# Feed-forward layers of a two-layer GLA and retention step, from direct tile products to 2x2 block products in Strassen's form

## The chip, the cores and the metric

The kernel runs on one core of one Trainium2 chip. The metric is device time in microseconds (us), the median of the runs shown. The engines are named as in the profile: PE is TensorE (PEld its weight loads), DVE is VectorE, ACT is ScalarE, POOL is GpSimd, SP is the engine that issues most transfers.

## What is computed

The reference runs 520 tokens (512 of a prompt and 8 of a decode batch) through two trunk layers of width 1024. Layer 0 mixes with a gated linear recurrence and a pooling mixer, layer 1 with retention. After each mixer comes the part that is changed here:

```python
def rms_norm(x, gain=None):
    x32 = x.astype(jnp.float32)
    y = x32 * lax.rsqrt(jnp.mean(x32 * x32, axis=-1, keepdims=True) + EPS)
    if gain is not None:
        y = y * gain.astype(jnp.float32)
    return y.astype(x.dtype)

def swiglu(h, w_gate, w_up, w_down):
    return (jax.nn.silu(h @ w_gate) * (h @ w_up)) @ w_down
...
        x = x + y
        x = x + swiglu(rms_norm(x, norm_ffn[i]), w_ffn_gate[i], w_ffn_up[i], w_ffn_down[i])
```

The hidden width is 2816, which is 22 tiles of 128. A final norm follows layer 1. All data are float32.

## The kernel before

Activations lie transposed: 128 channels on the partitions, 520 tokens along the free dimension, in two halves of 260. A float32 product is made from three reduced-precision ones (**three passes**): weights and activations are each split into a high part (the value rounded to fp32r) and a low part (the remainder), and high x high, high x low and low x high are summed in PSUM. `product` (line 1350, matmuls recorded at line 1361) does that for one output tile: for each of its k-tiles, three passes by two token halves, a matmul of 128 rows by 260 columns each.

Weights come in chunks of 1 MB (2048 columns of float32) into two buffers `raw`. ScalarE writes the high part (`hi`, line 351), VectorE the low part as `raw - whi` (`lo`, line 706). Both have two buffers, so that a chunk is split while the one before it is multiplied.

`ffn(l)` is written out per engine (ScalarE line 465, VectorE 937, TensorE 1607). Its first layer runs over 22 tiles n, each one weight chunk, a gate tile and an up tile (16 k-tile products, 96 matmuls). VectorE takes both from PSUM and scales them with the token's 1/rms (`taken`, line 722, with `rstd`), ScalarE applies silu, VectorE multiplies (line 958) and both write the high and low part of the hidden tile (lines 480 and 961). All 22 hidden tiles are kept. The second layer runs over 8 output tiles of 22 k-tiles (132 matmuls each), with chunks of 1408 columns, and adds to the residual `x` (`residual`, line 926).

The sum of squares for the next norm is made by GpSimd, tile by tile (`squares`, line 1223: `sq = x*x` at 1236, `acc += sq` at 1238), while the down tiles are finished; ones-vector matmuls add it over partitions (`norm_sum`, at the fifth k-tile of the first product behind the norm), and `norm_spread` spreads 1/rms over partitions at its eighth. GpSimd has no other work in the feed-forward layers. The last down tile of layer 1 (line 1862) is computed one token half after the other, and the sums and spreads of the final norm for the first part of the tokens (`y_sum`, `y_spread`, lines 1835 and 1847, `Y_AFTER`) lie between its matmuls, so that VectorE writes that part of y meanwhile (line 1214).

Each engine runs its own program in order; what orders them are semaphores. Loops over n are hardware loops (`Fori`).

Of the kernel before, what the change touches and what calls it, by code (L numbers as in the profile page):

```python
# [24 lines left out]
F32 = mybir.dt.float32  # L25
F32R = mybir.dt.float32r
ACT = mybir.ActivationFunctionType
ALU = mybir.AluOpType
# [11 lines left out]
W_FULL, W_HALF, W_DOWN = 2048, 1024, 11 * P  # L40
# [4 lines left out]
N_E, N_EO, N_F, N_D, N_OI, N_OO = 8, 4, FT, 16, 24, 8  # L45
C_E = 0
C_EO = C_E + N_E
C_F = [C_EO + N_EO, 0]
C_D = [C_F[0] + N_F, 0]
C_OI = C_D[0] + N_D  # L50
C_OO = C_OI + N_OI
C_F[1] = C_OO + N_OO
C_D[1] = C_F[1] + N_F

# [5 lines left out]
M_F = [M_EO + 8, 0]  # L60
M_D = [M_F[0] + 2 * FT, 0]
M_OI = M_D[0] + 8
M_OO = M_OI + 48
M_F[1] = M_OO + 8
M_D[1] = M_F[1] + 2 * FT

OO_ORDER = [8, 9, 10, 11, 4, 5, 0, 1, 2, 3, 6, 7, 12, 13, 14, 15]

Y_DVE, Y_POOL, Y_STORES = (0, 1, 2, 3, 4, 7), (5, 6), ((0, 1), (5, 6), (2, 3), (4, 7))
Y_AFTER = (4, 9)  # L70
# [11 lines left out]
def build(nc, io):  # L82
    at = nc.alloc_sbuf_tensor_at
    cursor = [16544]
# [7 lines left out]
    raw = [fixed(f"raw{i}", [P, W_FULL], F32) for i in range(2)]  # L92
    whi = [fixed(f"whi{i}", [P, W_FULL], F32R) for i in range(2)]
    wlo = [fixed(f"wlo{i}", [P, W_FULL], F32R) for i in range(2)]
    X_OFF = cursor[0]
    x = fixed("x", [P, KT, T], F32)
    h = [fixed("h_hi", [P, KT, T], F32R), fixed("h_lo", [P, KT, T], F32R)]
# [3 lines left out]
    PROB_AT = [sum(NP_ - P * i for i in range(j)) for j in range(BLK + 1)]  # L101
    osq = [sq, t0, rs, acc]
    qbuf = [sq, acc]
    RS_OFF = cursor[0] - 5 * ((TB + 31) // 32 * 32)
    ident = fixed("ident", [P, P], F32)
# [5 lines left out]
    R, TOP = cursor[0], 229344  # L111

    def region(name, shape, dt, off):

        size = int(np.prod(shape[1:])) * 4
        assert R + off + size <= TOP, (name, R + off + size - TOP)
        return at(name, shape, dt, offset=R + off), off + size


    hid_hi, o = region("hid_hi", [P, FT, T], F32R, 0)  # L120
    hid_lo, o = region("hid_lo", [P, FT, T], F32R, o)
# [31 lines left out]

    o32, oh = region("o32", [P, 16, T], F32, 0)
# [30 lines left out]
    with ExitStack() as ctx:  # L185
# [3 lines left out]
        ps = [ctx.enter_context(nc.psum_tensor(f"ps{i}", [P, 2, 512], F32)) for i in range(2)]  # L189
        ax = [ctx.enter_context(nc.psum_tensor(f"ax{i}", [P, 512], F32)) for i in range(4)]  # L190
# [5 lines left out]
        s_mm, s_out, s_half = sem("mtile_done"), sem("mtile_taken"), sem("half_mtile_done")  # L196
# [3 lines left out]
        s_reset, s_wgb, s_gsl, s_poolw, s_pbuf, s_invc = [sem(n + "_loaded") for n in  # L200
# [60 lines left out]
        def two(t):  # L261
            return t[:].rearrange("p (b n) -> p b n", b=2)
# [1695 lines left out]
```

## Time and profile before

| | |
|---|---|
| median of 3 runs | 1503.48 us (1501.36 to 1503.54) |
| span of the profiled execution, first to last instruction | 1500.0 us; its own time is given by this span alone |
| TensorE busy, matmuls | 1469.1 us (98%), 11754 |
| VectorE busy | 728.8 us (49%) |
| ScalarE busy | 475.5 us (32%) |
| GpSimd busy | 208.4 us (14%) |
| weights and other data read from memory | 140.46 MB, 110 GB/s over the span with what is written |

A profile page comes from one execution. Busy times of an engine are the union of its instructions; a matmul's own duration (some 283 ns) overlaps those of its neighbours, so that its cost in a stream is read from the number of matmuls in a stretch of time. A line can be that of a helper, which then stands for all its calls.

### The profile page before, as it was taken

The page shows a single profiled execution, that of the slowest core. Times are in us where ns is not written, and L with a number is a line of the kernel's source. Part 1 is how long each engine was busy: PE and PEld are TensorE (multiplying, and loading weights), DVE is VectorE, ACT ScalarE, POOL GpSimd, SP SyncE. Part 2 cuts the span into 40 slices and gives each one's busy share as a digit, 9 for nine tenths or more (in the row PEclk, how much of TensorE's full clock was granted, in tenths as well). Part 3 has the DMA queues.
Part 4 walks back from the last instruction along what each step waited for, and adds up shares of the span by engine and source line. Part 5 has one row for each costly group of instructions (what it writes and reads, how often), then busy time and mean ns, then how long its engine had stood idle before and what let it go on. Part 6 is the DMA issues. An engine that isn't in the chain of part 4 may idle for free.

```text
span 1500.0 us, 28016 instructions
## 1 busy us (share of the span) xinstructions
PE 1469.1 (98%) x11754; PEld 1426.6 (95%) x11754; DVE 728.8 (49%) x867; ACT 475.5 (32%) x547; POOL 208.4 (14%) x209
## 2 busy tenths in 40 slices
PE   6999999999999999999999999989999999999997
PEld 5989999999999999988989989979999999999997
DVE  6564544444443333465574773875444444443223
ACT  3432232222222212254263362463222222221111
POOL 6011130000000112014013041041210000000221
PEclk9999999999999999999999999999999999999998
DMA  6212122222222222555254263333222222222221
GB/s 236 85 61 93 54 88 85 84 97 99 84 75 77 95 97 90 219 175 183 85 204 154 98 232 111 140 140 142 85 99 99 84 84 98 97 66 78 96 97 57
DMA packets 32230, 165.84 MB, mean 111 GB/s; under 512 B 3904, under 2 KB 6224, under 8 KB 20400
## 3 DMA queue, kind: packets, MB, share of 16 engines
q1 hardware_dynamic: 21792, 126.90, 24.3%
q0 software_dynamic: 10384, 38.16, 7.1%
q8 instruction: 40, 0.66, 0.2%
q14 instruction: 14, 0.11, 0.0%
HBM read 140.46 MB, written 24.59 MB: 110 GB/s over the span
## 4 chain that ended last, share of the span: by engine, by line
PE 95%; DVE 2%; ACT 1%; POOL 1%; issue 0%; DMA 0%; DVEq 0%; SPq 0%; ACTq 0%; POOLq 0%
PE ps L1361 83%; PE ax L1722 2%; PE ax L1731 1%; PE ax L1704 1%; PE ps L1862 1%; PE ax L1651 1%; PE ax L1743 1%; PE ax L1379 1%; PE ax L1387 1%; DVE h_lo L711 1%; PE ax L1689 0%; PE ax L1530 0%; POOL acc L1233 0%; PE ax L1499 0%; DMA x<-in_x 0%
## 5 line engine op out<-in xcount | busy, mean ns | idle before, releaser
L1361 PE MATMUL ps<-h_hi,whi 128*128 128x260 f32 x2432 | 496.8, 285 | 1.3 <-DVE wlo L731 1.3
L1361 PE MATMUL ps<-h_hi,wlo 128*128 128x260 f32 x2432 | 491.1, 284 | 0.0
L1361 PE MATMUL ps<-h_lo,whi 128*128 128x260 f32 x2432 | 490.1, 283 | 0.0
L1361 PEld LDWEIGHTS ps<-h_hi,whi 128*128 128x128 f32 x2432 | 376.4, 189 | 8.0 <-issue 4.9
L1361 PEld LDWEIGHTS ps<-h_hi,wlo 128*128 128x128 f32 x2432 | 375.9, 189 | 0.0
L1361 PEld LDWEIGHTS ps<-h_lo,whi 128*128 128x128 f32 x2432 | 375.4, 189 | 0.0
L351 ACT ACTIVATE whi<-raw 128x2048 fp32r<-128x2048 f32 (+1 forms) x119 | 210.6, 1770 | 490.4 <-PE ps L1361 481.9
L706 DVE TENSOR_TENSOR wlo<-raw,whi 128x2048 fp32r<-128x2048 f32 (+1 forms) x119 | 255.5, 2147 | 128.9 <-ACT whi L351 128.7
L722 DVE TENSOR_TENSOR t<-ps,rstd 128x520 f32<-128x520 f32 x108 | 75.5, 699 | 274.8 <-PE ps L1361 269.1
L1361 PE MATMUL ps<-hid_hi,whi 128*128 128x260 f32 x660 | 133.2, 283 | 0.0
L1361 PE MATMUL ps<-hid_hi,wlo 128*128 128x260 f32 x660 | 132.7, 282 | 0.0
L1361 PE MATMUL ps<-hid_lo,whi 128*128 128x260 f32 x660 | 132.6, 282 | 0.0
L1361 PEld LDWEIGHTS ps<-hid_lo,whi 128*128 128x128 f32 x660 | 101.9, 188 | 0.0
L1361 PEld LDWEIGHTS ps<-hid_hi,wlo 128*128 128x128 f32 x660 | 101.7, 188 | 0.0
L1361 PEld LDWEIGHTS ps<-hid_hi,whi 128*128 128x128 f32 x660 | 101.6, 188 | 0.0
L1229 POOL TENSOR_TENSOR acc<-x 128x520 f32<-128x520 f32 x5 | 5.8, 1162 | 593.2 <-DVE x L722 538.9
L476 ACT ACTIVATE t<-t 128x520 f32<-128x520 f32 x44 | 28.2, 640 | 171.9 <-DVE t L722 171.9
L722 DVE TENSOR_TENSOR x<-ps,x 128x520 f32 (+1 forms) x31 | 21.7, 699 | 120.6 <-PE ps L1361 120.4
L1236 POOL TENSOR_TENSOR sq<-x 128x520 f32<-128x520 f32 x32 | 35.7, 1114 | 242.2 <-DVE x L722 241.5
L360 ACT ACTIVATE h_hi<-x,vec 128x520 fp32r<-128x520 f32 (+1 forms) x32 | 22.7, 726 | 126.5 <-DVE x L722 124.9
L1238 POOL TENSOR_TENSOR acc<-acc,sq 128x520 f32<-128x520 f32 x32 | 61.0, 1907 | 2.5
L1361 PE MATMUL ps<-o_hi,whi 128*128 128x260 f32 x256 | 52.7, 288 | 6.6 <-issue 2.9
(260 smaller groups left out, 1587.6 us busy)
## 6 DMA issues: line engine op xcount, KB each, us to landing
raw<-in_w_f SPq DMA_DIRECT2D x44, 1024.0 KB, 4.7
raw<-in_w_oi SPq DMA_DIRECT2D x24, 1024.0 KB, 4.7
raw<-in_w_d SPq DMA_DIRECT2D x32, 704.0 KB, 4.0
sring<-in_ret_in POOLq DMA_DIRECT2D x32, 512.0 KB, 4.8
out_ret_s<-sring POOLq DMA_DIRECT2D x32, 512.0 KB, 3.0
raw<-in_w_e SPq DMA_DIRECT2D x8, 1024.0 KB, 4.7
raw<-in_w_oo SPq DMA_DIRECT2D x8, 1024.0 KB, 4.7
raw<-in_w_eo SPq DMA_DIRECT2D x4, 1024.0 KB, 4.7
```

The lines of the kernel that those rows point to most:

```text
L351: act.activation(whi[slot][:, 0:size], raw[slot][:, 0:size], ACT.Copy).then_inc(s_whi, 1)
L360: act.activation(flat(h[0], m), flat(x, m), ACT.Copy, scale=gain(n, m)).then_inc(s_hhi, 1)
L476: act.activation(t1[:], t0[:], ACT.Silu).then_inc(s_sg, 1)
L706: dve.tensor_tensor(wlo[slot][:, 0:size], raw[slot][:, 0:size], whi[slot][:, 0:size].bitcast(F32), ALU.subtract).then_inc(s_wlo, 1)
L711: dve.scalar_tensor_tensor(out=flat(h[1], m), in0=flat(x, m), scalar=gain(n, m), in1=flat(h[0], m).bitcast(F32), op0=ALU.mult, op1=ALU.sub ...
L722: dve.tensor_tensor(out, ps[par][:, :, 0:HT], two(rstd) if other is None else other, op).then_inc(s_out, 1)
L1236: pool.tensor_tensor(sq[:], x[:, m, :], x[:, m, :], ALU.mult).then_inc(s_sq, 1)
L1238: pool.tensor_tensor(acc[:], acc[:], sq[:], ALU.add).then_inc(s_acc, 1)
L1361: ins = pe.matmul(dst[t], lhs(a, kw), rhs[b][:, kx, HT * t:HT * t + HT], start=(first and n == 0 and q == 0), stop=(last and n == len(ks_) ...
L1379: ins = pe.matmul(ax[3][:, col + i:col + i + 1], src[:, a:a + P], ones[:, 0:1], start=True, stop=True)
L1387: ins = pe.matmul(dst, rr[:, rcol + i:rcol + i + 1].to_broadcast([P, P]), ident[:, c:c + n], start=True, stop=True)
L1722: ins = pe.matmul(ax[q % 2][:, P * j:NP_], v[:, j, P * q:P * q + P], p_[:, PROB_AT[j]:PROB_AT[j + 1]], start=(j == 0 and n == 0), stop=(j ...
```

## The change

Both feed-forward layers are made from products of 2x2 blocks. One block row is a pair of k-tiles, one block column a pair of output tiles or the two token halves, and seven products stand for eight (Strassen's form with shared sums, as Winograd gave it). The three-pass scheme stays. For that:

- The first three gate and up tiles of a layer are computed as before (`plain`, with `rstd` applied behind). The other 19 tiles and the down layer are made of **units**: one step per hidden tile n (gate and up are the two output tiles of a block) or per pair of down tiles. A unit has seven products with four k-pairs each (three in the first down part), three passes, one token half of 260 columns: 84 (63) matmuls.
- The units need sums of weight blocks: four sums of 512 columns a step, made by **GpSimd** from the loaded chunk (`weight_sums`). ScalarE and VectorE split the seven blocks (four groups A to D of one or two blocks, 3584 columns a step) into high and low parts, each with a single buffer that is filled again as soon as its products are done.
- The activations need sums too, seven blocks for a pair of tiles: for h before the units (`h_sums`), for the hidden tiles as they come (`hid_after`); GpSimd adds, ScalarE and VectorE split. So h is multiplied with gain and 1/rms beforehand (`normed`, VectorE).
- The output of a unit is put together by ScalarE (copies of two products), VectorE (`added`, `outputs`) and GpSimd (`last_output`).
- The hidden layer is no longer kept whole: the down layer runs in three parts (hidden tiles 0 to 5, 6 to 13, 14 to 21), each added to `x`, between the gate and up steps.
- The squares for the next norm are made by ScalarE and summed by GpSimd; the sums and spreads of the final norm come behind the last unit.
- The first chunk of the retention projection goes into a buffer of its own, the loops of the layers are unrolled, buffers and semaphores are rearranged.

The diff, cut to its core:

```diff
+N_PLAIN = 3
+PARTS = ((0, 6), (6, 14), (14, 22))
+STEPS = [("g", n) for n in range(7)] + [("d", 0, j) for j in range(4)] + [("g", n) for n in range(7, 15)] \
+    + [("d", 1, j) for j in range(4)] + [("g", n) for n in range(15, 22)] + [("d", 2, j) for j in range(4)]
+PRODUCT_GROUP = {"a11": "A", "S2": "A", "S1": "B", "S3": "C", "a22": "C", "a12": "D", "S4": "D"}
+ORDER = ("a11", "S2", "S1", "S3", "a12", "a22", "S4")
+ORDER_LATE = ("a11", "S1", "a12", "S4", "S2", "S3", "a22")
+LATE = STEP_OF["d", 2, 0]
...
 GpSimd
+                def weight_sums(s, names):
...
+                        if s > N_PLAIN:
+                            pool.wait_ge(f_wlo, weights_done(l, s - 1, {"S1": "B", "S2": "A", "S3": "C", "S4": "D"}[name]))
...
+                        pool.tensor_tensor(wsum[:, SUM_AT[name], 0:n], wsum[:, source_of(s, one), 0:n],
+                                           wsum[:, source_of(s, other), 0:n], ALU.add).then_inc(f_ws, 1)
...
+                def last_output(s):
+                    pool.wait_ge(f_vw, unit_of(l, s) + 1)
...
+                    pool.tensor_tensor(yb[:, 2, :], vw[:, 1, :], vw[:, 0, :], ALU.add).then_inc(f_c22, 1)
...
+                for s in range(N_PLAIN, N_S):
...
+                        weight_sums(s + 1, ("S3", "S4"))
+                    if STEPS[s - 1][0] == "g" and s != LATE:
+                        hid_after(STEPS[s - 1][1])
+                    last_output(s)
+                    if s + 2 < N_S:
+                        weight_sums(s + 2, ("S1", "S2"))
...
+                            add_squares(m)
...
 VectorE
+                for s in range(N_PLAIN, N_S):
...
+                        hidden(s - 1)
...
+                        ffn_lo(l, s + 1, "A")
+                    added(s)
+                    if s != LATE:
+                        if more:
+                            ffn_lo(l, s + 1, "B")
+                        if before[0] == "g":
+                            hid_after(before[1])
...
+                    if more:
+                        ffn_lo(l, s + 1, "C")
+                    outputs(s)
+                    if step[0] == "d":
+                        other_halves(s)
+                    if more and s != LATE:
+                        ffn_lo(l, s + 1, "D")
...
+                    dve.tensor_tensor(vw[:], big[s % 2][:, 1:3, 0:HT], c2[:], ALU.add).then_inc(f_vw, 1)
...
+                    dve.tensor_tensor(yb[:, 0:2, :], big[s % 2][:, 0:2, 0:HT],
+                                      vw[:, 1:2, :].to_broadcast([P, 2, HT]), ALU.add).then_inc(f_cc, 1)
...
+                    dve.tensor_tensor(hb[:, n % 2], yb[:, 1:3, :], sg[:], ALU.mult).then_inc(f_h, 1)
...
 TensorE
+                def unit(s):
...
+                    for i, name in enumerate(order_of(s)):
+                        operand, bank = PRODUCTS[name]
+                        pe.wait_ge(f_wlo, weights_done(l, s, PRODUCT_GROUP[name]))
...
+                        if name == "a12":
+                            pe.wait_ge(f_cp, 2 * k + 1)
+                        if name == "S4":
+                            pe.wait_ge(f_cp, 2 * k + 2)
+                        if name == "a22":
+                            pe.wait_ge(f_vw, k + 1)
...
+                        for p_, slot in enumerate(slots):
+                            for q, (a, b) in enumerate(((0, 0), (0, 1), (1, 0))):
...
+                                ins = pe.matmul(big[s % 2][:, bank, 0:HT],
+                                                (fwhi, fwlo)[a][:, slot_of(s, name), P * p_:P * p_ + P],
+                                                (high, low)[b][:, slot, operand, :], start=(opens and p_ == 0 and q == 0),
+                                                stop=end, skip_group_check=True)
+                        ins.then_inc(f_p, 1)
...
-                    if t == 1 and n == Y_AFTER[0]:
-                        y_sum(0)
-                    if t == 1 and n == Y_AFTER[1]:
-                        y_spread(0)
-                ins.then_inc((s_half, s_mm)[t], 1)
+            y_sum(0)
+            y_spread(0)
             y_sum(1)
             y_spread(1)
```

In a step, ScalarE splits the four groups of the next step as its products come free, copies two products out of PSUM, and applies silu in two halves. `hid_after` is, for a pair of hidden tiles, four GpSimd sums of 260 columns and four splits on VectorE of 260, 260, 520 and 780 columns. `h_sums` does the same for a pair of k-tiles of h (splits of 260, 520 and 1040 columns). SP's loads keep their size of 1 MB a step (0.75 MB in the first down part) and wait until the step two before is split.

## Rows read from the trace of the kernel before

**Rows 1.** The page: busy time of each engine, and the chain that ended last.

```profile
PE 1469.1 (98%) x11754; PEld 1426.6 (95%) x11754; DVE 728.8 (49%) x867; ACT 475.5 (32%) x547; POOL 208.4 (14%) x209
...
PE 95%; DVE 2%; ACT 1%; POOL 1%; issue 0%; DMA 0%; DVEq 0%; SPq 0%; ACTq 0%; POOLq 0%
```

**Rows 2.** Windows: stretch (us), its length, busy time (instructions), clock, DMA.

```profile
core 0: us, PE busy (x) PEld busy (x) DVE busy (x) ACT busy (x) POOL busy (x), PEclk, DMA share, GB/s
...
249.00:470.00 221.00, 221.00 (x1843) 221.00 (x1842) 95.73 (x97) 59.43 (x58) 0.00 (x0) 1.00 0.25 86
470.00:595.00 125.00, 125.00 (x1043) 125.00 (x1042) 43.24 (x32) 26.32 (x24) 15.74 (x13) 1.00 0.27 92
1480.00:1500.00 20.00, 10.33 (x87) 10.07 (x85) 8.20 (x16) 1.36 (x5) 3.48 (x4) 0.79 0.31 107
```

**Rows 3.** Groups by form: weight splits on ScalarE; count, busy us, mean ns.

```profile
L351 ACT ACTIVATE whi<-raw 128x2048 fp32r<-128x2048 f32 x87 | 166.6, 1914 | 347.4 <-PE ps L1361 338.8 <-DMA raw<-in_w_oi 7.7 <-DMA raw<-in_w_e 0.8
...
L351 ACT ACTIVATE whi<-raw 128x1408 fp32r<-128x1408 f32 x32 | 44.1, 1378 | 143.0 <-PE ps L1361 143.0
```

**Rows 4.** Timeline of VectorE, undisturbed: two weight splits and two PSUM reads.

```profile
477.96 1.63 DVE L706 TENSOR_TENSOR wlo<-raw,whi 128x1408 fp32r<-128x1408 f32 x1 [5.61 <-ACT whi L351]
...
1119.70 2.29 DVE L706 TENSOR_TENSOR wlo<-raw,whi 128x2048 fp32r<-128x2048 f32 x1 [0.58 <-ACT whi L351]
...
734.55 0.70 DVE L1069 TENSOR_TENSOR t<-ps,cs 128x520 f32<-128x520 f32 x1 [3.82 <-PE ps L1361]
735.17 0.69 DVE L1070 TENSOR_TENSOR t<-ps,cs 128x520 f32<-128x520 f32 x1
```

**Rows 5.** Timeline of VectorE and GpSimd where both read two SBUF tensors, 1036 to 1053.

```profile
1037.10 1.88 DVE L711 SCALAR_TENSOR_TENSOR h_lo<-x,vec,h_hi  x1 [1.20 <-ACT h_hi L360]
...
1037.11 1.32 POOL L1238 TENSOR_TENSOR acc<-acc,sq 128x520 f32<-128x520 f32 x1
...
1048.46 2.29 DVE L706 TENSOR_TENSOR wlo<-raw,whi 128x2048 fp32r<-128x2048 f32 x1 [1.14 <-ACT whi L351]
...
1048.54 3.38 POOL L1238 TENSOR_TENSOR acc<-acc,sq 128x520 f32<-128x520 f32 x1
```

**Rows 6.** The same two engines, both always supplied, 7 to 20.

```profile
7.54 12.30 DVE L711 SCALAR_TENSOR_TENSOR h_lo<-x,vec,h_hi 128x520 fp32r<-128x520 f32 x8 [0.20 <-ACT h_hi L360]
...
11.57 1.33 POOL L1236 TENSOR_TENSOR sq<-x 128x520 f32<-128x520 f32 x1
12.98 1.63 POOL L1238 TENSOR_TENSOR acc<-acc,sq 128x520 f32<-128x520 f32 x1
14.76 1.33 POOL L1236 TENSOR_TENSOR sq<-x 128x520 f32<-128x520 f32 x1
```

**Rows 7.** The same two engines, VectorE reading one operand from PSUM, 688 to 691.

```profile
688.65 1.41 DVE L1011 SCALAR_TENSOR_TENSOR sring<-ax,ks,sring 128x512 f32<-128x512 f32 x2 [1.98 <-PE ax L1743]
689.97 0.98 DVE L1025 TENSOR_TENSOR tl<-acc,th 128x512 fp32r<-128x512 f32 x1
...
689.11 1.29 POOL L1285 TENSOR_TENSOR t<-t,t 128x512 f32<-128x512 f32 x1
```

**Rows 8.** Timeline around the start of the first feed-forward layer: ScalarE and VectorE.

```profile
212.38 0.70 DVE L722 TENSOR_TENSOR x<-ps,x 128x520 f32<-128x520 f32 x1 [3.38 <-PE ps L1361]
...
221.06 0.17 ACT L367 ACTIVATE rstd<-ax 128x8 f32<-128x8 f32 x1
```

**Rows 9.** Timeline of VectorE at the end, and the chain's last stream of matmuls.

```profile
1484.25 3.43 DVE L1214 SCALAR_TENSOR_TENSOR x<-x,vec,rstd 128x256 f32<-128x256 f32 x6 [2.30 <-ACT rstd L694]
1488.14 0.43 DVE L1202 TENSOR_TENSOR x<-ps,x 128x260 f32<-128x260 f32 x1 [0.47 <-PE ps L1862]
...
1490.26 0.18 DVE L1211 RECIPROCAL rr<-rt 128x3 f32<-128x3 f32 x1 [1.22 <-ACT rt L696]
1491.85 3.58 DVE L1214 SCALAR_TENSOR_TENSOR x<-x,vec,rstd 128x264 f32<-128x264 f32 x6 [1.41 <-ACT rstd L699]
...
1484.99 3.13 PE ps L1862 x26
```

More of the change, by code:

```diff
@@ new lines, in groups_of, with weights_done, chunk_done, unit_of @@
+def groups_of(s):
+    return ("gate", "up") if s < N_PLAIN else ("B", "D", "A", "C") if s == LATE + 1 else ("A", "B", "C", "D")
+WG_AT = [sum(len(groups_of(r)) for r in range(s)) for s in range(N_S + 1)]
+def weights_done(l, s, group):
+    return l * WG_AT[N_S] + WG_AT[s] + groups_of(s).index(group) + 1
+def chunk_done(l, s):
+    return l * WG_AT[N_S] + WG_AT[s + 1]
+def unit_of(l, s):
+    return l * (N_S - N_PLAIN) + s - N_PLAIN
+def product_done(l, s, name):
+    return 7 * unit_of(l, s) + order_of(s).index(name) + 1
@@ L83, in build @@
     at = nc.alloc_sbuf_tensor_at
-    cursor = [16544]
+    cursor = [8352]
     def fixed(name, shape, dt):
@@ new lines, in _ @@
+            with dve.Fori(0, N_OO // 2 - 1) as i:
+                for j in range(2):
+                    out_tile(2 * i + j, j)
+            for j in range(2):
+                out_tile(N_OO - 2 + j, j, last=True)
+            ffn(1)
+            last = unit_of(1, N_S - 1)
+            banks = big[(N_S - 1) % 2]
+            dve.wait_ge(f_c22, last + 1)
+            dve.tensor_tensor(x[:, 7, HT:T], x[:, 7, HT:T], yb[:, 2, :], ALU.add).then_inc(f_xb, 1)
+            dve.wait_ge(f_xa, 24)
+            dve.wait_ge(s_acc, 37)
@@ L1269, in dec_load @@
+            for m in range(KT):
+                squares(1, m, (s_out, M_EO + m + 1))
+            ffn(0)
             def dec_load(hh, b):
@@ L1607, in ffn @@
             def ffn(l):
-                c0, m0, d0, dm = C_F[l], M_F[l], C_D[l], M_D[l]
-                def pair(i, first=False):
-                    for j in range(2):
-                        n = 2 * i + j
-                        pe.wait_ge(s_wlo, c0 + n + 1)
-                        for u in range(2):
-                            start = first and j == 0 and u == 0
-                            product(m0 + 2 * n + u, (m0 + u) % 2, KS, weights(j, P * u, 256), h, True, True,
-                                    before=h_ready(1 + 2 * l) if start else None,
-                                    after=norm_inside(1 + 2 * l) if start else None)
@@ L1620, in ffn @@
-                pair(0, first=True)
-                with pe.Fori(1, N_F // 2) as i:
-                    pair(i)
-                def hid_ready(k):
-                    if k >= FT - 4:
-                        pe.wait_ge(s_hidlo, FT * l + k + 1)
-                def down(m, u, check=False):
-                    for half in range(2):
-                        pe.wait_ge(s_wlo, d0 + 2 * m + half + 1)
-                        product(dm + m, (dm + u) % 2, [(k, 11 * half + k) for k in range(11)], weights(half, 0, P),
-                                (hid_hi, hid_lo), half == 0, half == 1, before=hid_ready if check else None)
@@ L1640, in _ @@
+                for s in range(N_PLAIN):
+                    for up in range(2):
+                        plain(s, up)
+                for s in range(N_PLAIN, N_S):
+                    unit(s)
             ffn(0)
```

832 lines of the change are left out of this document (637 added, 195 removed).

## Prediction

> **What bounds the kernel now.** I read the page first: TensorE is busy 98% of the span and holds 95% of the chain that ended last; VectorE is at half load, GpSimd at 14% [rows 1]. The windows by stage say what that means in a feed-forward layer: TensorE never pauses at full clock, 1843 matmuls in 221 us and 1043 in 125 us, so **0.120 us a matmul**; GpSimd does nothing while gate and up run [rows 2]. A layer of 22x96 + 8x132 = 3168 matmuls takes 380 us: 11.52 us for a hidden tile, 126.7 us for the down part. Fewer matmuls are therefore worth their full price, as long as the other engines keep up. So the question is what the timelines of VectorE and GpSimd show when both work.
>
> **What is removed.** A layer has 3x96 plain matmuls, 19x84 in gate and up units, 4x63 + 8x84 in down units: 2808, that is 360 fewer. Over both layers 720x0.120 = 86 us, if TensorE stays the bound. A unit would then take 10.08 us (7.56 in the first down part).
>
> **What is added, and where it meets.** VectorE and GpSimd shut each other out when VectorE reads two SBUF tensors [rows 5]. A GpSimd sum that starts with a 2048-column split takes 3.38 instead of 1.32 us; it ends at 1051.92, 1.17 us after the split. A VectorE split that starts with a GpSimd sum takes 1.88 us; it ends at 1038.98, 0.55 us after the sum. So one waits for the other's whole instruction, as if for one port. Read from these rows, a GpSimd sum holds it 1.17/520 = 2.25 ns a column, a VectorE split 0.55/520 = 1.06; the difference of two undisturbed splits, (2.29-1.63)/640, gives 1.03 [rows 4], which I take. With both always supplied, two VectorE splits, one square and one sum share a period of 14.76-11.57 = 3.19 us [rows 6], about the sum of their holds: a port in full use. VectorE instructions with one operand in PSUM don't take part: two of them, 1.41 us together, cover most of a GpSimd sum that still takes 1.29 us [rows 7].
>
> What holds the port in a gate-and-up step: on VectorE 3584 columns of weight splits, 520 of `hidden`, and 1820 per two steps for the hidden splits: 5014x1.03 = 5.2 us. On GpSimd four weight sums of 512 (4x1.15 = 4.6), two sums of 260 on average for the hidden tile and one in `last_output` (3x0.585 = 1.75): 6.35 us. Together **11.55 us a step**, against TensorE's 10.08 and the 11.52 of before. The port, not TensorE, sets the pace, and the saving in the first layer is spent. `added` and `outputs` read PSUM: 0.62 us each on VectorE (start to start of [rows 4]), no port time. ScalarE's slope is (1914-1378)/640 = 0.84 ns a column with 0.2 us each [rows 3]: four splits 3.8 us, seven or eight short ones about 3 us; not the bound. SP's loads are the same bytes at a quarter of the DMA's time [rows 2].
>
> How full can the port be? GpSimd's third weight sum waits for VectorE's split of group C, which ScalarE can prepare only after a22; a22 waits for `added`, behind group A's split in VectorE's queue; after an odd hidden tile ScalarE's C also stands behind three chained GpSimd sums. VectorE's own work, with gaps, is near 7.1 us; add the GpSimd holds that its 1.24 us of PSUM reads do not cover (6.35-1.24) and it is 12.2 us. I take **12.0 us** (bounds 11.55, the port alone, and 13.5, all holds of both engines serial with their gaps): 19x(12.0-11.52) = +9 us a layer, from 0 to +38.
>
> Down units, by the same prices: the first part 2688 split columns, 780 of residual, four sums of 384 and one of 260: 7.6 us, against TensorE's 7.56; I take 8.2. The second: 10.0 of port against 10.08; I take 10.3. The third has two squares added by GpSimd and, in layer 0, two splits of the next h, some 13 us in its second unit, but no weights behind the last: 10.7 on average. 4x(8.2+10.3+10.7) = 117 against 126.7: -10 us (-14 to -3).
>
> **The start of a layer.** 1/rms is ready about 9 us after the first plain product begins (212.4 to 221.2 [rows 8]); only then can h be scaled. Before unit 3 may start, VectorE scales eight tiles (8x0.54), splits h sums (4x1820 columns), four weight groups, two hidden tiles: 19 us of port; GpSimd makes 20 sums of 260 and two of 512: 14 us. With 3 us of PSUM reads that ends near 9+36 = 45, while the plain products with their norm matmuls end near 37. Stall: **+8** (+4 if reads overlap, +16 if each sum, ScalarE split and VectorE split follow one another). The third down part needs hidden tile 21 at once: `outputs`, silu, `hidden`, sums, splits, some 8 us of chain against two products that don't need it: **+3** (0 to +6).
>
> **Handover and end.** Behind layer 0 the two last squares go over ScalarE (0.64 each by its price above, two splits of h between them) and GpSimd (1.3 each) before the norm sum: +3 (0 to 5). At the end, y's first part used to be written under the matmuls that end at 1488.12 [rows 9]. Now both parts follow the last unit, and 3.4 us of VectorE writing, a sum, root and spread are exposed: +6 (3 to 10).
>
> **Sum.** A layer +9-10+8+3 = +10; two, +20; with handover and end **+29**. Lower ends: 0-14+4+0 = -10 a layer, -17 in all; upper ends: 38-3+16+6 = 57, +129 in all. The profiled span is 1500.0 us, which is 3.5 below the runs' median; I add that, so 1532.
>
> A rule speaks against the change's division of work. VectorE adds two 512-column tensors in 0.55 us of port (0.98 us less a wait of 0.43 [rows 7]), GpSimd in 1.15; with all four weight sums on VectorE the port would fall to 9.1 us a step. The Trainium skill says it too ("GPSIMD Engine Reference", Engine selection): elementwise work on two inputs belongs on VectorE, GpSimd being about half as fast. The trace agrees: 1.15 against 0.55 us of port. By the same page (Performance versus the Vector engine: 4497 ns for 2048 columns) the four weight sums would hold 4.5 instead of 4.6 us, the sum hardly moved, an estimate from that page.
>
> **Rivals.**
> *The port is packed* (chance 0.20). If GpSimd's and VectorE's waits always fill each other's gaps, as in [rows 6], steps take 11.55 us and the lower ends hold: 1500-17+3.5, about **1487**: faster. For it: that stretch. Against it: there neither engine waited for TensorE or ScalarE. It decides from below 11.7 us a step.
> *TensorE keeps the bound* (0.16). GpSimd runs ahead by its lookahead (two sums two steps early) while VectorE idles, and small sums hold less than by columns. At 10.4 us a step: 19x(-1.1) = -21, down 4x(7.8+10.1+10.2)-127 = -14, start +5, third part +3: -27 a layer, -54+9 in all, about **1458**. For it: 98% TensorE now and VectorE at half. Against it: [rows 5], whose holds must be a tenth smaller for that.
> *Waits on top of the port* (0.16). Each weight group has one buffer, so a late split stops TensorE, whose product then comes late for the next split. From 13.5 us a step: +38, down 0, start +12, third +4: 54 a layer, 1503.5+108+9, about **1620**. For it: the chain of four engines per step. Against it: a group has four products (5.8 us) from release to next use.
>
> **How the numbers follow.** My forecast has 0.48, with 1512 to 1565 as its own range. A measurement of this kernel tells 0.2% from no change, 3 us. Faster are the second rival and most of the first (0.17+0.15) = 0.32; within 3 us, what is left of the first and the low edge of the forecast: 0.06; slower 0.62. The range 1450 to 1600 leaves out half of the second rival and most of the third.
>
> **What would show it.** About 11040 matmuls instead of 11754. GpSimd near 60% busy in the feed-forward windows, its 512-column sums far above 1.3 us, VectorE's 1024-column splits near 2 instead of 1.2; TensorE waiting for the low weights and `vw`, some 83% busy per window; unit steps near 12 us. A first unit some 8 us late. If sums and splits overlap in time undisturbed, or steps last 10.1 us, I am wrong; also if TensorE's granted clock, 1.00 in all these stretches and 0.79 only at the end where it is half idle [rows 2], falls in the steps.

## The result and the profile after

The changed kernel takes **1573.2 us** (median of 4 runs, 1571.69 to 1574.96) against 1503.33 us for the kernel before in the same runs: ratio **1.0468**, 95% interval 1.0453 to 1.0483. Slower, by 70 us, where the forecast was 1532, 29 us more. The profiled execution spans 1570.2 us against 1500.0, a difference of 70.2.

The page of the kernel after, busy times and the chain that ended last (they answer to [rows 1]):

```profile
PE 1438.6 (92%) x11044; PEld 1378.3 (88%) x11044; DVE 1153.8 (73%) x1242; ACT 665.4 (42%) x975; POOL 795.7 (51%) x623
...
PE 56%; DVE 20%; issue 9%; POOL 8%; ACT 5%; DMA 2%; DVEq 0%; ACTq 0%; POOLq 0%; SPq 0%
```

Some 710 matmuls are gone, but TensorE holds 56% of the chain where it held 95%. VectorE and GpSimd, 49% and 14% busy before, are now in it with 28% together.

Windows of the kernel after over the units of layer 0, cut at the first matmul of each stretch: units 3 to 6, first down part, 7 to 14, second down part, 15 to 21, third down part; then two steps alone (columns as in [rows 2]):

```profile
258.88:307.74 48.86, 44.71 (x337) 43.95 (x338) 44.57 (x37) 23.51 (x40) 39.47 (x30) 0.93 0.23 76
307.74:345.75 38.01, 33.22 (x254) 32.01 (x253) 33.10 (x38) 15.85 (x27) 26.28 (x20) 0.96 0.28 98
345.75:443.01 97.26, 85.52 (x675) 83.17 (x673) 84.21 (x71) 45.70 (x77) 81.21 (x56) 0.98 0.25 87
443.01:489.14 46.13, 43.37 (x338) 42.26 (x337) 38.22 (x37) 18.83 (x27) 29.92 (x20) 0.96 0.26 92
489.14:576.66 87.52, 77.80 (x590) 75.82 (x589) 78.22 (x65) 41.10 (x69) 75.39 (x50) 0.94 0.24 85
576.66:625.48 48.82, 43.56 (x338) 42.27 (x336) 40.83 (x42) 25.43 (x37) 30.20 (x22) 0.97 0.25 87
...
393.84:418.13 24.29, 21.04 (x170) 20.44 (x169) 21.62 (x18) 11.92 (x21) 21.39 (x15) 1.00 0.26 88
```

The 19 gate-and-up units take 48.86+97.26+87.52 = 233.6 us, 12.3 each; eight in the middle take 12.16. The down units take 9.5, 11.5 and 12.2 on average. In the last line, two steps at full clock, VectorE and GpSimd both show a busy share near 88% and TensorE has pauses. A busy share near 88% on two engines at once looks like two nearly full engines; what it is made of stands in the groups and the timeline.

Groups by form of the kernel after (count, busy us, mean ns):

```profile
L1195 DVE TENSOR_TENSOR fwlo<-wsum,fwhi 128x1024 fp32r<-128x1024 f32 x174 | 308.6, 1780 | 57.3 <-ACT fwhi L602 56.7
...
L1270 DVE TENSOR_TENSOR vw<-ax,c 128x520 f32<-128x520 f32 x32 | 22.0, 686 | 1.7 <-PE ax L2205 1.7
...
L1703 POOL TENSOR_TENSOR wsum<-wsum 128x512 f32<-128x512 f32 x216 | 356.4, 1658 | 109.5 <-DVE fwlo L1195 81.0 <-DMA wsum<-in_w_g 18.1 <-DMA wsum<-in_w_c 2.0
```

Timeline of the kernel after, VectorE and GpSimd in these steps:

```profile
401.11 2.31 DVE L1195 TENSOR_TENSOR fwlo<-wsum,fwhi 128x1024 fp32r<-128x1024 f32 x1
403.34 0.69 DVE L1270 TENSOR_TENSOR vw<-ax,c 128x520 f32<-128x520 f32 x1
...
406.98 1.23 DVE L1195 TENSOR_TENSOR fwlo<-wsum,fwhi 128x1024 fp32r<-128x1024 f32 x1 [1.12 <-ACT fwhi L602]
...
400.66 1.68 POOL L1703 TENSOR_TENSOR wsum<-wsum 128x512 f32<-128x512 f32 x1 [1.16 <-DVE fwlo L1195]
402.30 1.72 POOL L1707 TENSOR_TENSOR tb<-hb 128x260 f32<-128x260 f32 x1
...
407.15 2.21 POOL L1703 TENSOR_TENSOR wsum<-wsum 128x512 f32<-128x512 f32 x1
```

The split of 1024 columns at 401.11 begins while a GpSimd sum runs, and takes 2.31 us. The one at 406.98 begins before the next sum, and takes 1.23 us; there it is the sum, begun at 407.15, that takes 2.21 us, where a sum of 512 columns took 1.29 in [rows 7]. So whichever begins second waits. The mean of these splits over the whole kernel, 1780 ns, lies between. The weight sums of 512 columns take 1658 ns in the mean. The reads of PSUM (`vw`, 686 ns) keep their time, as in [rows 7]. So a part of both busy shares is waiting for the other engine.

Waits of TensorE in the kernel after (total, times, longest):

```profile
PE ax L2205 <- DVE vw L1270: 26.6, 18, 2.1
PE ax L2205 <- DVE fwlo L1195: 25.5, 25, 2.0
PE ax L2205 <- issue: 18.9, 2, 9.5
```

The third line is the start of the two layers, 9.46 us in layer 0. The second row below is the first unit's first matmul, the first the splits that ended its wait; the others are the end, where the last unit is followed by the two writes of y with a root and a spread between them (they answer to [rows 9]).

Timelines of VectorE and TensorE, kernel after:

```profile
257.10 2.28 DVE L1195 TENSOR_TENSOR fwlo<-wsum,fwhi 128x1024 fp32r<-128x1024 f32 x2
...
258.88 0.56 PE L2205 MATMUL ax<-hc_hi,fwhi 128*128 128x260 f32 x1 [9.46 <-issue]
...
1557.48 3.41 DVE L1638 SCALAR_TENSOR_TENSOR x<-x,vec,rstd 128x256 f32<-128x256 f32 x6 [1.54 <-ACT rstd L951]
...
1563.19 3.57 DVE L1638 SCALAR_TENSOR_TENSOR x<-x,vec,rstd 128x264 f32<-128x264 f32 x6 [2.03 <-ACT rstd L956]
```

### The profile page after: what moved, and what is told of

It reads as the page before. It is cut to its first block, busy times and chain, and to the rows that moved or that the text cites. A ratio compares the mean times of both kernels' runs of the same rounds, so it can differ in the third digit from the quotient of the medians.

```text
span 1570.2 us, 27623 instructions
## 1 busy us (share of the span) xinstructions
PE 1438.6 (92%) x11044; PEld 1378.3 (88%) x11044; DVE 1153.8 (73%) x1242; ACT 665.4 (42%) x975; POOL 795.7 (51%) x623
## 4 chain that ended last, share of the span: by engine, by line
PE 56%; DVE 20%; issue 9%; POOL 8%; ACT 5%; DMA 2%; DVEq 0%; ACTq 0%; POOLq 0%; SPq 0%
PE ps L1894 32%; DVE fwlo L1195 9%; PE ax L2205 6%; PE ps L2205 6%; POOL wsum L1703 3%; ACT fwhi L602 2%; PE ax L2304 2%; DMA wsum<-in_w_g 2%; DVE yb L1276 2%; POOL tb L1714 1%; DVE x L1291 1%; PE ax L2313 1%; DVE vw L1270 1%; DVE g_lo L1207 1%; PE ax L2286 1%
## 5 line engine op out<-in xcount | busy, mean ns | idle before, releaser
L1703 POOL TENSOR_TENSOR wsum<-wsum 128x512 f32<-128x512 f32 (+1 forms) x248 | 397.0, 1608 | 131.7 <-DVE fwlo L1195 97.2
L1195 DVE TENSOR_TENSOR fwlo<-wsum,fwhi 128x1024 fp32r<-128x1024 f32 (+3 forms) x260 | 393.5, 1521 | 64.3 <-ACT fwhi L602 63.7
L602 ACT ACTIVATE fwhi<-wsum 128x1024 fp32r<-128x1024 f32 (+3 forms) x260 | 239.6, 930 | 183.7 <-PE ax L2205 86.8
L2205 PE MATMUL ax<-hc_hi,fwhi 128*128 128x260 f32 x560 | 170.9, 305 | 62.6 <-DVE vw L1270 26.2
L2205 PE MATMUL ax<-hc_hi,fwlo 128*128 128x260 f32 x560 | 166.8, 298 | 0.0
L2205 PE MATMUL ax<-hc_lo,fwhi 128*128 128x260 f32 x560 | 166.4, 297 | 0.0
L1894 PE MATMUL ps<-hb_hi,whi 128*128 128x260 f32 x736 | 151.3, 287 | 0.0
L2205 PE MATMUL ps<-hc_hi,fwhi 128*128 128x260 f32 x504 | 143.8, 285 | 8.2 <-DVE vw L1270 8.2
L1894 PE MATMUL ps<-hb_hi,wlo 128*128 128x260 f32 x736 | 147.9, 282 | 0.0
L1894 PE MATMUL ps<-hb_lo,whi 128*128 128x260 f32 x736 | 147.8, 282 | 0.0
```

The source lines that it names most:

```text
L602: act.activation(fwhi[:, slot:slot + n, 0:P * pairs_of(s)], src, ACT.Copy).then_inc(f_whi, 1)
L1195: dve.tensor_tensor(fwlo[:, slot:slot + n, 0:P * pairs_of(s)], src, fwhi[:, slot:slot + n, 0:P * pairs_of(s)].bitcast(F32), ALU.subtract). ...
L1703: pool.tensor_tensor(wsum[:, SUM_AT[name], 0:n], wsum[:, source_of(s, one), 0:n], wsum[:, source_of(s, other), 0:n], ALU.add).then_inc(f_w ...
L1894: ins = pe.matmul(dst[t], lhs(a, kw), rhs[b][:, kx, HT * t:HT * t + HT], start=(first and n == 0 and q == 0), stop=(last and n == len(ks_) ...
L2205: ins = pe.matmul(big[s % 2][:, bank, 0:HT], (fwhi, fwlo)[a][:, slot_of(s, name), P * p_:P * p_ + P], (high, low)[b][:, slot, operand, :], ...
```

## The experiments

The theory was the forecast's: VectorE's instructions with two SBUF operands and GpSimd's sums exclude one another, so that their holds add up. Rivals for the lost time: GpSimd alone is too slow for its sums; TensorE's clock; the order in VectorE's queue, which makes `vw` late. The first four kernels below, and the one with two sums moved, were run once each; the others six to ten times.

**Less work on GpSimd.** From the second unit of a layer on, GpSimd's weight sums take 8 columns instead of 512 or 384; the rest of each sum is left out.

```diff
-                    n = P * pairs_of(s)
+                    n = P * pairs_of(s) if s == N_PLAIN else 8
```

> From the second unit of a layer on, GpSimd adds only 8 of the 512 columns of each weight sum; the rest of the sums is left out, all else stays. Theory (the port that VectorE and GpSimd share sets the pace): port time of a gate-and-up unit falls from 11.55 to about 7.1 us, TensorE becomes the bound, units go from 12.4 to 10.1-10.5 us and the time to 1450-1480 us. Rival 1 (TensorE's clock falling in the waits costs the time): the waits go too, so the time falls as well, by 20-40 us, but units stay above 11 us. Rival 2 (the chain over four engines and the queue order set the pace, whatever the port does): units stay above 11.5 us, the time above 1540 us.

**Less work on VectorE.** GpSimd keeps its sums; VectorE writes 8 columns of each low weight part from the second unit on and leaves out the rest.

```diff
+                c = P * pairs_of(s) if s <= N_PLAIN else 8
-                dve.tensor_tensor(fwlo[:, slot:slot + n, 0:P * pairs_of(s)], src,
+                dve.tensor_tensor(fwlo[:, slot:slot + n, 0:c], src[:, :, 0:c],
```

> VectorE writes only 8 columns of each low weight block from the second unit on; the rest of the low parts is left out, GpSimd's sums are whole. Theory (shared port): port time of a unit falls from 11.55 to about 7.9 us, GpSimd's 512-column sums fall from 1.66 to about 1.3 us though nothing of GpSimd was touched, units take 10.1-10.5 us, the time 1450-1480 us. Rival (GpSimd alone is too slow with its 7.9 us of sums and its place in the chain): its sums stay near 1.6 us, the units above 11.5, the time above 1540 us.

**Measured:** 1463.05 and 1454.49 us (before: 1501.48). A window of 80 us in the steps, kernel with small sums:

```profile
360.00:440.00 80.00, 80.00 (x669) 80.00 (x668) 59.72 (x72) 45.04 (x70) 32.16 (x51) 1.00 0.27 97
```

The same window, kernel with small splits:

```profile
360.00:440.00 80.00, 80.00 (x668) 80.00 (x667) 38.55 (x71) 44.33 (x69) 61.05 (x52) 1.00 0.30 106
```

Its groups by form, GpSimd's weight sums:

```profile
L1704 POOL TENSOR_TENSOR wsum<-wsum 128x512 f32<-128x512 f32 x216 | 314.6, 1464 | 44.8 <-DVE fwlo L1196 15.6 <-DMA wsum<-in_w_g 15.1 <-POOL wsum L1704 0.9
```

VectorE's weight splits in the kernel with small sums:

```profile
L1195 DVE TENSOR_TENSOR fwlo<-wsum,fwhi 128x1024 fp32r<-128x1024 f32 x174 | 219.6, 1265 | 106.8 <-ACT fwhi L602 106.4
```

In these windows TensorE has no pause in either kernel: 0.120 us a matmul, units of 10.09 us; in the first down part 7.56, but for the last unit of the second kernel (8.8). In the second, GpSimd makes all its sums, at 61 us in 80, and TensorE is not late: **GpSimd alone is fast enough**. In the first, VectorE makes all its splits in 60 us of 80. What was not touched got shorter: the splits fall from 1780 to 1265 ns in the first, the sums from 1658 to 1464 ns in the second. The latter were expected at about 1300; VectorE's other instructions with two SBUF operands still meet them. Each engine fits beside TensorE; the two together don't. These two kernels also bound what the change could be worth without that: some 38 and 47 us, with stalls at the start of a layer and of the third down part still in them.

**The clock.** The mean granted clock of the kernel after is 0.966, that is (1-0.966)x2x1570 = some 107 us at the lower level, against 21 before. Seven more matmuls into unused columns of PSUM stand in each unit ahead of product a12, 434 in all (they alter the kernel's result; it serves for its time alone).

```diff
+                        if name == "a12":
+                            for _ in range(7):
+                                pe.matmul(big[s % 2][:, 3, HT:512], fwhi[:, slot_of(s, "a12"), 0:P],
+                                          high[:, slots[0], 1, 0:512 - HT], start=True, stop=True, skip_group_check=True)
```

> Seven more matmuls in every unit ahead of product a12 (into unused PSUM columns, result unused), 0.8 us of TensorE work that lies where TensorE waits for a22 afterwards in most units. Rival (the clock): the pauses get shorter, the clock falls less often (108 us at half clock in the changed kernel), the time falls by 15-40 us. Theory (port): a pause only becomes work, gate-and-up units stay at 12.1-12.6 us; less clock loss (some 0.5 us a dip) and more work in the units that did not wait balance, the time is 1565-1585 us.

**Measured:** 1573.4 us, clock 0.979. The page's first line:

```profile
PE 1467.3 (93%) x11478; PEld 1411.2 (90%) x11478; DVE 1159.5 (74%) x1242; ACT 666.4 (42%) x975; POOL 800.9 (51%) x623
```

434 more matmuls (52 us at 0.120) and over a third less time at the lower clock (some 66 us) leave the time as it was. Two effects offset each other in this: from first matmul to first matmul, unit 6 of layer 0, which TensorE bounds, takes 10.91 us instead of 10.09, while unit 13, in which the clock had fallen, takes 13.30 instead of 14.53. So this run alone doesn't say what the clock costs. The last line of the first windows does: at a granted clock of 1.00 throughout, the two steps take 24.29 us, 12.15 each, as much as the mean of the eight. The same two steps of layer 1, with one fall of the clock in them, take 24.90. At 0.6 us a fall, the 15 falls in the units (those at the start of a layer left aside) come to some 9 of the 70 us, an estimate. The clock is not the cause of the long step.

**The order in VectorE's queue.** `vw` is added ahead of group A's low parts instead of behind them.

```diff
-                    elif more:
-                        ffn_lo(l, s + 1, "A")
                     added(s)
                     if s != LATE:
                         if more:
+                            ffn_lo(l, s + 1, "A")
                             ffn_lo(l, s + 1, "B")
```

> VectorE adds up vw (what product a22 waits for) ahead of group A's low parts instead of behind them; all sums stay on GpSimd, nothing is left out. If the shared port sets the pace, it holds the same 11.55 us a step as before the edit: the wait ahead of a22 (2.1 us in odd steps) shrinks, but comes back ahead of other groups (a12, S3 or the next unit's a11), gate-and-up units stay at 11.8 to 12.4 us, and the time lies between 1550 and 1578 us; only the first down part, whose port time is near TensorE's, falls from 9.5 towards 8.5 us a unit. If the order in VectorE's queue sets the pace, the units fall to 10.5 to 11.2 us and the time to 1500 to 1530 us.

**Measured:** 1563.21 us. The same two steps as in the last window above:

```profile
394.19:418.10 23.91, 20.97 (x171) 20.38 (x170) 22.38 (x19) 11.57 (x20) 21.01 (x15) 1.00 0.25 89
```

Its first down part and its units 7 to 14:

```profile
307.32:348.66 41.34, 34.61 (x254) 33.50 (x253) 37.10 (x38) 17.44 (x30) 28.07 (x24) 0.92 0.26 90
348.66:442.10 93.44, 83.45 (x675) 81.45 (x674) 87.00 (x70) 43.71 (x75) 78.52 (x53) 1.00 0.26 91
```

TensorE in unit 11, kernel after and this kernel:

```profile
404.18 0.36 PE L2205 MATMUL ax<-hc_hi,fwhi 128*128 128x260 f32 x1 [1.85 <-DVE vw L1270]
...
400.55 0.39 PE L2204 MATMUL ax<-hc_hi,fwhi 128*128 128x260 f32 x1 [1.86 <-DVE fwlo L1195]
```

24.29 us became 23.91: the wait of 1.85 us ahead of a22 is gone, and one of 1.86 us ahead of S3 stands in its place. The eight units take 11.68 us each instead of 12.16, just below the range expected and far from the 10.5 to 11.2 of the rival. The first down part did not fall to 8.5 us a unit but rose from 9.5 to 10.3: that detail was wrong. The order is worth 10 of the 70 us; for the rest it moves the wait, as the port theory has it.

**Sums moved to VectorE.** Two (S3, S4) or all four weight sums go to VectorE; a helper there has the waits and the addition that `weight_sums` had on GpSimd. S3 and S4 stand behind `hidden`, S1 and S2 ahead of group C's low parts.

```diff
                     if s == LATE:
-                        hid(before[1], ("second", "second_sums"))
+                        hid(before[1], ("second",))
+                    if more:
+                        weight_sums(l, s + 1, ("S3", "S4"))
+                    if s == LATE:
+                        hid(before[1], ("second_sums",))
...
+                    if s + 2 < N_S:
+                        weight_sums(l, s + 2, ("S1", "S2"))
```

> Two of the four weight sums (S3, S4) go to VectorE, two stay on GpSimd. By the port: 5014x1.03 ns of VectorE, 2x0.53 and on GpSimd 2x1.15+1.75 us, 10.3 us a step for the port alone; by VectorE's own work of 7.1+1.3 us and the GpSimd holds that its 1.24 us of PSUM reads don't cover (4.05-1.24) it is 11.2 us. So gate-and-up units of 11.1 to 11.5 us and a time about half way between all sums on GpSimd (1573 us) and none (1507.5 us): 1530 to 1550 us. If the place in VectorE's queue counts more than the port, the two sums ahead of vw make the wait ahead of a22 longer by 1.3 us and eat the gain: 1560 us or more.

> All four weight sums of a unit on VectorE (from the second unit on) in place of GpSimd, nothing left out. Theory (port): VectorE holds the port 0.53 us for 512 columns where GpSimd holds it 1.15, so port time of a unit falls from 11.55 to 9.1 us; VectorE's own work rises to about 9.6 us with 1 us of waits: units of 10.5-11.2 us, the time 1475-1510 us, at or below the kernel before. Rival (VectorE's queue is the bound, since it carries all chains): units of 12 us and more, the time 1560 us or above.

**Measured:** 1545.45 us with two sums moved, 1507.51 with four (ratio 1.0035, interval 1.0024 to 1.0046). Windows of two steps, kernel with two sums moved:

```profile
391.75:415.16 23.41, 20.69 (x170) 20.34 (x169) 23.31 (x23) 12.01 (x20) 13.63 (x11) 1.00 0.25 91
```

Kernel with four sums moved:

```profile
385.05:406.70 21.65, 20.71 (x171) 20.36 (x170) 21.51 (x27) 12.14 (x20) 7.34 (x6) 1.00 0.27 98
```

Per step 12.15, 11.70 and 10.83 us, for a port that by the prices of the forecast is held for 11.55, 10.3 and 9.1: giving VectorE more to do makes the kernel faster, by 28 and 66 us. With two sums the step is a little longer than the 11.1 to 11.5 expected. With four, VectorE shows 21.51 of 21.65 us busy, its waits for GpSimd's remaining sums (7.34 us) included: now **VectorE is the bound**, and the kernel with all sums on VectorE, below, shows that its own work alone fills the step. The Trainium skill ("GPSIMD Engine Reference", Engine selection) puts elementwise work on two inputs on VectorE; this run agrees, 66 us faster than with GpSimd's four sums.

**The sums put later.** As the four sums on VectorE, with S3 and S4 behind `vw` and group B, and S1 and S2 behind `outputs`.

```diff
-                    if more:
-                        weight_sums(l, s + 1, ("S3", "S4"))
                     if s == LATE:
+                        weight_sums(l, s + 1, ("S3", "S4"))
...
                             ffn_lo(l, s + 1, "B")
+                            weight_sums(l, s + 1, ("S3", "S4"))
...
                     outputs(s)
...
+                    if s + 2 < N_S:
+                        weight_sums(l, s + 2, ("S1", "S2"))
```

> As the kernel with all four weight sums on VectorE (1507.5 us), but S3 and S4 stand behind vw and group B's low parts in VectorE's queue and S1 and S2 behind the outputs. The port's holds don't change. If vw came late there because of the queue (waits of 0.65 to 0.9 us ahead of a22 in gate-and-up units, 1.5 us in the first down part), these waits go: gate-and-up units 10.1 to 10.4 us, first down part 7.6 to 8.2 us, time 1475 to 1490 us. If VectorE's own work with its waits for GpSimd (10.8 us a step) is the bound by now, only the first down part gains, some 6 us a layer: 1493 to 1500 us.

**All sums on VectorE.** Also those for h and the hidden tiles and `last_output`; only the squares stay on GpSimd. The helpers move unchanged; in a step their calls stand behind `vw`:

```diff
                     added(s)
+                    if s != LATE and before[0] == "g":
+                        hid_adds(before[1])
+                    last_output(s)
```

> As the kernel with the late sums, and the sums for h and the hidden tiles and the last output on VectorE too, so that GpSimd has nothing but the squares in the feed-forward layers. VectorE then has (5014+2048+780)x1.03 = 8.1 us of port work, 1.24 us of PSUM reads and some 0.8 us of gaps a step, 10.1 us, and no instruction of GpSimd to wait for. If exclusion costs more than the 0.34 us that VectorE takes for a sum of 260 columns, units come near TensorE's 10.08 (10.1 to 10.4 us), the start of the layer and the third down part shorten by 2 to 4 us each, and the time is 1460 to 1485 us. If VectorE's own load is the bound, units rise to 10.7 to 11 us and the time is 1500 us or more.

**GpSimd's sums under VectorE's PSUM reads.** As the later sums; GpSimd keeps `last_output` and one sum per hidden tile, with a wait that starts them beside a read of PSUM.

```diff
 GpSimd, last_output
+                    if s + 1 < N_S:
+                        pool.wait_ge(f_wlo, weights_done(l, s + 1, "C"))
 GpSimd, one sum of a hidden tile
+                            pool.wait_ge(f_wlo, weights_done(l, s + 1, "A"))
```

> As the kernel with the late sums (1504.84 us, VectorE without a pause in the steps, 21.25 us for two gate-and-up steps), but GpSimd's remaining sums of 260 columns are placed under VectorE's PSUM reads: the last output waits until group C's low parts are written, so that it starts with the outputs' read of PSUM, and one sum per hidden tile waits for group A's low parts, so that it starts with the addition of vw; two of three sums behind an odd hidden tile go to VectorE; in the third down part's first step all three do, ahead of the weight sums. If GpSimd holds a port that VectorE's PSUM reads don't need, six holds of 0.585 us a pair no longer cost VectorE 2.7 us of its 21.25, against 0.7 us of new sums: 19.2 us a pair, so that TensorE's 20.17 sets the pace: gate-and-up units at 10.1 to 10.2 us, first down part at 8.1 to 8.7, and the time is 1475 to 1487 us. If GpSimd delays VectorE whatever VectorE reads, or the added waits make vw and the outputs late, units stay at 10.5 us or more and the time at 1497 us or more.

**Measured:** 1504.84, 1503.47 and 1505.71 us; ratios 1.0014 (1.0004 to 1.0024), 0.999 (0.9979 to 1.0) and 1.0025 (1.0015 to 1.0036). All three missed the gain that was hoped for. Windows of the kernel with the later sums: first down part, units 7 to 14, two steps alone:

```profile
301.38:337.25 35.87, 31.89 (x254) 30.50 (x253) 34.88 (x53) 15.50 (x27) 5.46 (x5) 1.00 0.30 104
337.25:422.21 84.96, 82.36 (x674) 81.25 (x673) 83.62 (x104) 46.79 (x78) 28.12 (x23) 1.00 0.28 100
...
379.53:400.87 21.34, 20.60 (x171) 20.32 (x170) 21.20 (x28) 11.92 (x21) 7.44 (x6) 1.00 0.28 100
```

Two steps of the kernel with all sums on VectorE:

```profile
382.84:404.03 21.19, 20.46 (x171) 20.28 (x170) 21.05 (x33) 12.02 (x21) 0.00 (x0) 1.00 0.28 101
```

Two steps of the kernel with sums under the PSUM reads:

```profile
380.08:401.40 21.32, 20.67 (x171) 20.32 (x169) 20.63 (x29) 12.15 (x20) 2.96 (x4) 1.00 0.28 100
```

VectorE is busy 97 to 99% of each line, and the three divisions of the small sums come out alike: what leaves the one engine comes back on the other. Without any GpSimd instruction two steps hold 21.05 us of VectorE, 10.5 a step; the estimate in the expectation of the sums under PSUM (19.2 us for two steps) was too low. That the placing itself works is seen in the timelines of that kernel, GpSimd and VectorE:

```profile
382.44 0.74 POOL L1798 TENSOR_TENSOR yb<-vw 128x260 f32<-128x260 f32 x1 [5.19 <-DVE fwlo L1195]
...
382.19 0.69 DVE L1289 TENSOR_TENSOR yb<-ps,vw 128x520 f32<-128x520 f32 x1
382.80 1.66 DVE L1220 TENSOR_TENSOR wsum<-wsum 128x512 f32<-128x512 f32 x2
```

The sum lies beside the PSUM read and takes 0.74 us instead of the 1.03 us mean of `last_output` in the kernel after, but it starts 0.25 us late and the two sums behind it take 1.66 us where they take 1.41 elsewhere. The Trainium skill ("Perfetto Trace Analysis", Optimizing Scalar/DVE Operations) warns that moving work between VectorE and GpSimd may not help, as they share a port. For these small sums the runs agree, 1503.5 to 1505.7 us; for the large weight sums it did help, by 66 us.

**The stalls.** Two kernels on the later sums. The first: at the third down part VectorE makes hidden tile 21 ahead of group D and of two weight sums, and `vw` ahead of group A.

```diff
                     if s == LATE:
+                        ffn_lo(l, s, "D")
                         hid(before[1], ("second",))
-                        weight_sums(l, s + 1, ("S3", "S4"))
+                        weight_sums(l, s + 1, ("S1", "S2", "S3", "S4"))
...
-                        for group in ("B", "D", "A"):
+                        for group in ("B", "D"):
                             ffn_lo(l, s + 1, group)
...
                     added(s)
+                    if s == LATE:
+                        ffn_lo(l, s + 1, "A")
...
-                    if s + 2 < N_S:
+                    if s + 2 < N_S and s + 1 != LATE:
                         weight_sums(l, s + 2, ("S1", "S2"))
-                    if more and s != LATE:
+                    if more and s != LATE and s + 1 != LATE:
                         ffn_lo(l, s + 1, "D")
```

> As the kernel with the late sums (1504.84 us), only the first step of the third down part is changed: VectorE makes hidden tile 21 as soon as its silu is there, ahead of two weight sums and group D's low parts (2.9 us in the trace), and adds vw ahead of group A's low parts of the next step. If these waits of TensorE (3.64 us for the hidden tile's low parts and 1.9 us for vw) are a matter of VectorE's order, 2 to 3 us a layer go: 1498 to 1501 us. If VectorE's total work in the third part is what counts, the moved sums come back as a longer wait in the next units: 1503 us or more.

The second also computes four tiles of a layer as direct products; the lists of the layer's start get the splits and takes of the fourth tile.

```diff
-N_PLAIN = 3
+N_PLAIN = 4
...
-        (2, "gate"): 0, (2, "up"): 2}
+        (2, "gate"): 0, (2, "up"): 2, (3, "gate"): 4, (3, "up"): 2}
...
-                        pe.wait_ge(f_tk, 2 * N_PLAIN * l + 1 + up)
+                        pe.wait_ge(f_tk, 2 * N_PLAIN * l + 2 * (s - 2) + 1 + up)
```

> As the run before, and four tiles instead of three of each layer are computed as direct products (12 matmuls more a layer, 1.4 us of TensorE), while VectorE prepares h and its sums. In the kernel with the late sums TensorE waits some 8 us for that, and VectorE has no pause there. If the start is bound by VectorE's fixed work of some 19 us of port and the direct tile only needs some 4 us of VectorE more, the wait falls from 8 to about 1 us and the tile's 11.5 us replace a unit's 10.6: 4 to 7 us a layer, 1484 to 1492 us, the first version faster than both kernels. If the direct tile's splits and takes delay VectorE by as much as the tile covers, nothing is won: 1497 us or more.

**Measured:** 1501.48 us (ratio 0.9991, 0.9982 to 1.0) and **1493.19 us (ratio 0.994, interval 0.9922 to 0.9957)**, faster than both kernels. The gain of the second over the first, 8.3 us for both layers, is at the low end of the expected 4 to 7 us a layer, and both kernels ended just above their ranges (1498 to 1501 and 1484 to 1492 us). TensorE still waits for the low weights of direct products, by its waits at their line in the second kernel:

```profile
PE ax L2191 <- DVE fwlo L1200: 10.3, 4, 4.9
```

Four waits, 10.3 us in both layers, the longest 4.9 us ahead of the fourth tile's up part; with the later sums the pause ahead of the first unit of layer 0 was 9.43 us. So about half of the stall is covered, and the rest has moved ahead by a tile.

## Why the forecast was right and wrong

Right: that the kernel gets slower; the mechanism, against the three rivals tried; that TensorE stops being the bound; GpSimd's and VectorE's instructions growing where they meet; the 11044 matmuls; the first unit late by 9.46 us against 8; end 5.7 against 6 (17.6 us behind the last unit against 11.9). The handover cost 5.1 us against 3 (from the last unit's end to the next layer's first values 14.2 us, before 9.1), just outside its bounds of 0 to 5. GpSimd's share was higher than the 60% named (84% in units 7 to 14) because its records contain the waiting; TensorE's 88% was higher than 83%. The clock did fall in the steps, which the forecast had called a sign against it: it had no term for that. By the estimate above the falls make some 9 of the 70 us; the long step is there without them.

Wrong: **the size of the unit terms**, above all of the down units. Per layer, forecast and measured (layer 0):

| term | forecast | measured |
|---|---|---|
| 19 gate-and-up units against 11.52 us each | +9 (12.0 us) | +14.8 (233.6-218.9; 12.3 us) |
| down part with its late third part, against 126.7 | -10+3 | +6.3 (38.01+46.13+48.82 = 132.96) |
| start | +8 | +9.5 |

That is +30.6 instead of +10 (layer 1, whose units take 365.3 instead of 366.6 us, has some 29); 30.6+29+5.1+5.7 = 70.4, for the 70.2 us of the spans.

The step that failed is "*Down units, by the same prices: ... 7.6 us, against TensorE's 7.56; I take 8.2*", and so on to 10.3 and 10.7. Measured, the down units took 9.5, 11.5 and 12.2 us: 13 of the 20 us a layer by which the forecast was too low. For the gate-and-up units the forecast added VectorE's own time, PSUM reads and gaps included, to GpSimd's holds that these reads don't cover; that gave 12.2, it took 12.0, and the eight units in the middle took 12.16. For the down units it counted the port alone and a margin of 0.3 to 0.6 us.

In the first part units took 9.5 us although the port (7.6) and TensorE (7.56) each had room. The run with small sums, where this part takes 7.56 us a unit, shows that GpSimd's holds make the difference. How they add up is argued: done as for the gate-and-up units, with VectorE's time taken from the run with the later sums (34.88 us, less 16 sums of 0.47), a unit has some 6.8 us of VectorE and 4.0 us of GpSimd holds, of which 1.6 are covered, 9.3 us. This estimate was made with the result known; the 34.88 us contain waits for GpSimd's last output, up to 0.6 us a unit. In the second part the excess is not spread over the units. The middle two take 10.2 us, as forecast; the first takes 14.4, the last 11.3.

That first unit belongs to a second miss. Units whose hidden tile two steps back is odd cost 2.3 us more than the others (13.3 against 11.0 in TensorE's timeline, units 11 and 12): VectorE comes to that tile's three chained sums and 1300 columns of splits in one step, and the next unit's weights stand behind them. The first unit of the second down part stands two steps behind tile 13. In the kernel with the extra matmuls, where the clock doesn't fall in it, it takes 13.2 us like the others; the rest of its 14.4 goes with the fall. Kernel after, then the kernel with the extra matmuls:

```profile
443.01:457.45 14.44, 12.36 (x86) 11.77 (x85) 11.83 (x10) 5.51 (x9) 9.39 (x7) 0.88 0.21 74
...
442.80:456.01 13.21, 11.64 (x94) 11.05 (x93) 11.09 (x10) 5.79 (x10) 8.61 (x7) 1.00 0.21 81
```

The forecast spread that tile's work over two steps; with one buffer per weight group little of the excess can be carried from one to the next (argued, no run was made for it).

Of the rivals, *the port is packed* failed by the same measure (12.16 us where it needed 11.7), *TensorE keeps the bound* by the first windows, and *waits on top of the port* had the direction of the error, but 13.5 us a step only in every second one. The sentence that four sums on VectorE would lower the port to 9.1 us a step had the direction right (66 us) and was not the whole: at 10.5 us VectorE itself takes over.

Not settled: by what rule VectorE's time and GpSimd's holds add up where the port has room, as in the first down part.

## What to carry to other kernels

When work moves from TensorE to VectorE and GpSimd, add up for each step what both hold of what they share, and then add VectorE's whole time to the GpSimd holds that it doesn't cover; do it for every kind of step, also where the port alone seems to have room. Here the second sum gave 12.2 us for 12.16 and, with the result known, 9.3 for 9.5; it is an estimate and not a rule that was tested. A busy share of two engines that exclude each other contains their waiting, so the useful test is to make one engine's work tiny and look whether the other's instructions shrink. Additions of two tensors belong on VectorE until VectorE itself is full, and then the order in its queue (3.4 us with the third down part) and the cover at the start of a stage (8.3 us) were worth more than another division (1.4 us at most).

## What the hardware showed that was not expected

In the kernel after, the granted clock fell to the lower of its two levels in 15 of the 62 units, each time after a pause of TensorE of 1.8 to 2.1 us, but not after every such pause: it fell after the one at 427 us and not after those at 378 and 402 us (each 1.84 or 1.85 us). A fall cost little. It lasted 3.4 us, in which some 1.7 us of matmuls are held back, and pairs of steps with and without one differ by some 0.6 us (24.9 against 24.3 us for units 11 and 12 in the two layers); the rest took the place of a wait.
